# Windowed attention on eight cores: keys and values in their natural layout, two heads on the halves of the array, sums of weights as products

**Profiler page.** How to read it: one execution, slowest core, us unless ns; L and a number is a source line. 1 busy time by engine, 2 the same in 40 slices (tenths; PEclk the granted TensorE clock), 3 DMA queues, 4 the chain that set the end, 5 groups by cost and what they waited for, 6 DMA issues and landing times.

```text
span 1513.3 us, 23147 instructions; the slowest of 8 cores (1510.5 to 1513.3 us)
## 1 busy us (share of the span) xinstructions
PE 1439.8 (95%) x8317; PEld 788.5 (52%) x8317; DVE 626.2 (41%) x1191; ACT 388.3 (26%) x638; POOL 129.2 (9%) x202
## 2 busy tenths in 40 slices
PE   4788999999999988996999999999999999999999
PEld 1344555555555545553777555545555555555554
DVE  1324523522532276554666444465253252243225
ACT  3341011011011255664555222243101101100110
POOL 1001000000000006734000000000000000000000
PEclk9889999999999999998999999999999999999999
DMA  9706051051002232206111452205512304100005
GB/s 214 173 0 89 17 81 32 1 82 31 15 15 40 43 164 80 35 15 93 26 29 29 118 147 42 51 27 79 89 28 38 61 15 63 35 15 1 1 22 209
DMA packets 43727, 88.81 MB, mean 59 GB/s; under 512 B 25472, under 2 KB 27072, under 8 KB 42336
## 3 DMA queue, kind: packets, MB, share of 16 engines
q0 software_dynamic: 16464, 48.14, 19.9%
q1 hardware_dynamic: 27152, 39.18, 8.0%
HBM read 114.97 MB, written 18.38 MB: 88 GB/s over the span
## 4 chain that ended last, share of the span: by engine, by line
PE 92%; DVE 3%; ACT 2%; issue 2%; DMA 1%; POOL 0%; DVEq 0%; ACTq 0%; SPq 0%; POOLq 0%
PE ps L374 42%; PE ps L393 21%; PE ps L455 5%; PE ps L547 4%; PE ps L575 4%; PE ps L581 4%; PE ps L598 3%; DVE hT L763 2%; PE ps L558 2%; PE ps L356 1%; PE ps L516 1%; PE ps L480 1%; DMA X<-xin 1%; ACT rstd L635 1%; PE ps L442 1%
## 5 line engine op out<-in xcount | busy, mean ns | idle before, releaser
L374 PE MATMUL ps<-hT,ring 128*128 128x448 bf16 (+1 forms) x3520 | 662.0, 351 | 26.8 <-DVE hT L763 25.9
L374 PEld LDWEIGHTS ps<-hT,ring 128*128 128x128 bf16 x3520 | 347.1, 99 | 339.4 <-issue 43.5
L777 DVE TENSOR_TENSOR Abuf<-ps,sl 128x448 bf16<-128x448 f32 (+1 forms) x220 | 134.4, 611 | 528.0 <-PE ps L374 508.6
L393 PE MATMUL ps<-Abuf,Wo 128*128 128x448 bf16 (+1 forms) x1760 | 330.9, 347 | 0.0
L649 ACT ACTIVATE sl<-ps 128x448 bf16<-128x448 f32 (+1 forms) x220 | 117.3, 534 | 754.2 <-PE ps L374 753.9
L393 PEld LDWEIGHTS ps<-Abuf,Wo 128*128 128x128 bf16 x1760 | 172.2, 98 | 150.7
L796 DVE SCALAR_TENSOR_TENSOR X<-ps,X 128x448 f32<-128x448 f32 (+1 forms) x320 | 195.6, 611 | 118.4 <-PE ps L393 115.3
L982 POOL DMA_DIRECT2D ring<-wst x71 | 38.2, 541 | 1089.7 <-PE ps L374 767.2
L455 PE MATMUL ps<-hT,ring 128*128 128x448 bf16 (+2 forms) x480 | 93.8, 346 | 0.0
L763 DVE SCALAR_TENSOR_TENSOR hT<-X,colv,rstd 128x448 bf16<-128x448 f32 (+1 forms) x120 | 76.5, 669 | 26.0 <-ACT rstd L637 26.0
L455 PEld LDWEIGHTS ps<-hT,ring 128*128 128x128 bf16 x480 | 47.4, 99 | 38.7
(11 more groups left out here) (95 smaller groups left out, 782.2 us busy)
## 6 DMA issues: line engine op xcount, KB each, us to landing
ring<-wst POOLq DMA_DIRECT2D x63, 512.0 KB, 5.8
Wo<-wo POOLq DMA_DIRECT2D x12, 768.0 KB, 14.6
X<-xin SPq DMA_DIRECT2D x10, 896.0 KB, 31.2
xsp<-X SPq DMA_DIRECT2D x5, 1792.0 KB, 5.8
X<-xsp SPq DMA_DIRECT2D x5, 1792.0 KB, 18.8
y_out<-X SPq DMA_DIRECT2D x6, 896.0 KB, 3.6
ring<-wst POOLq DMA_DIRECT2D x8, 384.0 KB, 7.2
Wo<-wo POOLq DMA_DIRECT2D x4, 512.0 KB, 19.1
```

The costliest lines, as they stand in the source:

```text
L374: mm = T.matmul(ps[:, bk, 0:n], lhsT=w[:, kc, 128 * half:128 * half + 128], rhs=hT[:, kc, c0s[g]:c0s[g] + n], start=(kc == 0), stop=(kc == ...
L393: mm = T.matmul(ps[:, bk, 0:n], lhsT=Wo[qi % 2][:, jj, 128 * m:128 * m + 128], rhs=Abuf[:, jj, c0s[g]:c0s[g] + n], start=(jj == 0), stop=( ...
L777: V.tensor_tensor(out=Abuf[:, j - QUARTERS[qi][0], c0s[g]:c0s[g] + n], in0=ps[:, ffn_bank[f, kind, qi, a, b, 1], 0:n], in1=slt[i % 3][:, 0:n],
```

**Timings so far.**

| what | value |
|---|---|
| executions before | 1687.8 us median of 3 (1515.09 to 1802.6) |
| the profiled execution's own time | 1514.32 us |
| its span, slowest of 8 cores (1510.5 to 1513.3) | 1513.3 us |
| mean granted TensorE clock, all cores | 0.985 to 0.986 |
| busy over the span: TensorE (PE) / VectorE (DVE) / ScalarE (ACT) / GpSimd (POOL) | 95% / 41% / 26% / 9% |
| chain of work that ended last | PE 92%, DVE 3%, ACT 2%, issue 2%, DMA 1% |
| table loads on ScalarE in the whole span | 14, of which one in the attention stage |
| PE busy in 740 to 800 us, inside the attention stage | 60.0 of 60 us, clock 1.00 |

**Task.**

```
x = x + 0.5*SwiGLU_1(rmsnorm(x));  h = rmsnorm(x);  u,q,k,v,ga,gb = split(h @ w_in)
q = rmsnorm per head; k = rmsnorm per head        # 16 query heads, 2 key/value heads, head size 64
# a block of 64 queries reads its own 64 keys and the 128 before them (3 chunks of 64)
s = q . k / 8;  w = exp(s) / (sum(exp(s)) + exp(sink[head]));  yb = w @ v
ya = (multi-scale causal window means of u - u) @ pool_w * scale
x = x + (sigmoid(ga) * (ya @ w_pool_proj) + sigmoid(gb) * (yb @ w_attn_proj)) @ w_out
x = x + 0.5*SwiGLU_2(rmsnorm(x))                  # D = 1024, D_FF = 2816, bf16 products, f32 sums
# sample streams: 32 new frames each, 128 cached keys and values before them
```

**Patch.**

- Keys are stored once, two heads on the two halves of the partitions, and values once, frames on the partitions; both are written straight from PSUM by VectorE. The clearing, the spreading transfers and the diagonal copies are gone.
- The heads of the query buffer are reordered, so that head m and head 8+m share a column block, each on its half. A score product has 64 rows of contraction, and the two heads' products stand one after the other on the two halves of the array's rows.
- Two blocks of 64 queries make a pair: 17 pairs in 18 turns, the last pair being the sample streams. Each turn has three sets of exponentials (2 x 512 columns each).
- The values product has the values as weights and the exponentials moving, so it comes out with features on the partitions and there is no transpose. The sum of the weights is a product with ones of the same shape.
- The reciprocal of the sum is taken on ScalarE as Exp(-Ln(x)) over 2 x 512 columns, once per pair.
- Two or three gate steps stand between the pieces of a pair; gates, scores and sums take turns on three pairs of PSUM banks, and the values have two banks of their own.
- The last group's window map moves from before the stage into its first turn.

```diff
+GATES = [[0, 1]]
+for _p in range(1, NP + 1):                       # NP = 17
+    _n = GATES[-1][-1] + 1
+    GATES.append(list(range(_n, min(40, _n + (3 if _p in (3, 7, 11, 15) else 2)))))
...
+    for p in range(NP + 1):
+        gates = GATES[p]
+        turn += [("a", p, 0)] * (p < NP) + [("g", gates[0])]
+        turn += [("a", p, 1)] * (p < NP - 1) + [("g", x) for x in gates[1:2]]
+        turn += [("b", p)] * (p < NP) + [("d", p - 1) if p else ("y",)] + [("g", x) for x in gates[2:]]
+    turn_pair = {x: n % 3 for n, x in enumerate(turn)}
...
@@ TensorE: scores
-                for i in range(3):
                     for h in range(2):
-                        mm = T.matmul(ps[:, i, 256 * h:256 * h + 256],
-                                      lhsT=kT[:, h, x - 2 + i, :, :].rearrange("p a b -> p (a b)"),
-                                      rhs=qT[:, 4 * h:4 * h + 4, 64 * x - HALO:64 * x - HALO + 64], start=True, stop=True)
+                for h in range(2):
+                    mm = T.matmul(ps[:, bk + h, :], lhsT=kT[64 * h:64 * h + 64, k0:k0 + 128], rhs=q[h], start=True, stop=True)
...
+        def scores_rest(p):
...
+                for h in range(2):
+                    T.matmul(ps[0:64, bk + h, :], lhsT=kT[64 * h:64 * h + 64, k0:k0 + 64], rhs=q0[h], start=True, stop=True)
+                    mm = T.matmul(ps[64:128, bk + h, :], lhsT=kT[64 * h:64 * h + 64, k0 - 64:k0], rhs=q1[h], start=True, stop=True)
@@ TensorE: values and sums
-                        for i in range(3):
-                            mm = T.matmul(o, lhsT=pt[:, i, 256 * h + 128 * b2:256 * h + 128 * b2 + 128],
-                                          rhs=Vb[:, x - 2 + i, h, :, :].rearrange("k p e -> k (p e)"),
-                                          start=(i == 0), stop=(i == 2))
...
-            for b in range(nb_):
-                mm = T.transpose(out=psb[:, 5, 128 * b:128 * b + 128], in_=yt[:, b, :], identity=cb[:, 2, :])
...
+                for out, ones in ((6, False), (bk, True)):
+                    for u in range(2):
+                        for h in range(2):
+                            T.matmul(ps[64 * h:64 * h + 64, out + u, :],
+                                     lhsT=cb[:, 2, 0:64] if ones else Vt[:, p + u, 64 * h:64 * h + 64],
+                                     rhs=pt[u][:, h, :], start=True, stop=False)
+                for out, ones in ((6, False), (bk, True)):
+                    for u in range(2):
+                        r = slice(64 * u, 64 * u + 64)
+                        for h in range(2):
+                            mm = T.matmul(ps[64 * h:64 * h + 64, out + u, :],
+                                          lhsT=cb[r, 2, 0:64] if ones else Vt[r, p + 1 - u, 64 * h:64 * h + 64],
+                                          rhs=pt[2][r, h, :], start=False, stop=True)
...
@@ TensorE: order of a turn
+        for p in range(NP + 1):
+            gates = GATES[p]
+            if p < NP:
+                scores_block(p, 0)
+            gate(gates[0])
+            if p < NP - 1:
+                scores_block(p, 1)
+            for it in gates[1:2]:
+                gate(it)
+            if p < NP:
+                scores_rest(p)
+            if p:
+                attend(p - 1)
+            else:
+                take("y")
+                for c in (3, 2, 1, 0):
+                    pool_map(NG - 1, c)
+            for it in gates[2:]:
+                gate(it)
...
@@ ScalarE
+        def reciprocals(p):
+            d = rden[:] if p < NP - 1 else rden[:, 0, :]
+            act.wait_ge(DA, p)
+            S.activation(out=d, in_=d, func=AF.Ln).then_inc(*DL(p))
+            act.wait_ge(DL, p)
+            S.activation(out=d, in_=d, func=AF.Exp, scale=-1.0).then_inc(*DR(p))
...
+        for p in range(NP + 1):
+            gates = GATES[p]
+            if p < NP:
+                block_exps(p, 0)
+            if p >= 2:
+                reciprocals(p - 2)
+            tanh_a(gates[0])
+            if p < NP - 1:
+                block_exps(p, 1)
+            for it in gates[1:2]:
+                tanh_a(it)
+            if p < NP:
+                rest_exps(p)
+            for it in gates[2:]:
+                tanh_a(it)
+        reciprocals(NP - 1)
...
@@ VectorE
-                V.reciprocal(out=d_, in_=d_).then_inc(*DR(u, h))
...
+            V.tensor_tensor(out=o, in0=i, in1=esk[:].unsqueeze(1).unsqueeze(3).to_broadcast([128, 2, 8, n]),
+                            op=ALU.add).then_inc(*DA(p))
...
+            V.tensor_tensor(out=q, in0=o, in1=d, op=ALU.mult).then_inc(*QC(p))
...
@@ GpSimd and transfers
-        G.memset(kT[:], 0.0).then_inc(*KZ("k"))
-        G.memset(Vb[:], 0.0).then_inc(*KZ("v"))
...
-                for h in range(2):
-                    for p in range(2):
-                        Q.dma_start(out=kT[64 * p:64 * p + 64, h, ch0:ch0 + 7, p, :],
-                                    in_=ktm[g % 2][64 * h:64 * h + 64, :].rearrange("p (c q) -> p c q", q=64)).then_inc(*KSP[g](h, p))
...
```

More of the change, by code:

```diff
@@ L106, in mixer_steps, with pair_groups, v_tiles @@
             yield s[0], g, int(s[1:2] or 0), y
-UNITS = [("m", pc) for pc in range(2, NCH - 1)] + [("s", s) for s in range(2)]
-NU = len(UNITS)
+NP = 17
+GATES = [[0, 1]]
+for _p in range(1, NP + 1):
+    _n = GATES[-1][-1] + 1
+    GATES.append(list(range(_n, min(40, _n + (3 if _p in (3, 7, 11, 15) else 2)))))
+def pair_groups(p):
+    lo = HALO + 128 * p
+    return sorted({lo // GW, min(lo + 127, TOK - 1) // GW})
+def v_tiles(g):
+    t = C0[g]
+    out = []
+    while t < C0[g] + GW:
+        n = min(128 - t % 128, C0[g] + GW - t)
+        out.append((t, n, t % 128))
+        t += n
+    return out
 def program(counted):
@@ L325, in program @@
     ends = []
-    for kind, g, i, y in list(mixer_steps()) + [("", NG, 0, (NG - 1, c)) for c in (3, 2, 1, 0)]:
+    for kind, g, i, y in mixer_steps():
         for key, end in (((("y",) + y) if y else None, (YD,) + (y or ())),
-                         ((kind, g, i), {"k": (KN, g), "v": (VC, g), "u": (UC, g, i), "q": (QN, g, i), "": None}[kind])):
-            if key is None or end is None:
+                         ((kind, g, i), {"k": (KN, g), "v": (VC, g), "u": (UC, g, i), "q": (QN, g, i)}[kind])):
+            if key is None:
                 continue
@@ L337, in program @@
             n += 1
+    turn = []
+    for p in range(NP + 1):
[4 more added lines that the diff above has]
+    turn_pair = {x: n % 3 for n, x in enumerate(turn)}
+    turn_end = [(EX,) + x if x[0] in "ab" else (MT, x[1]) if x[0] == "g" else (DA, x[1]) if x[0] == "d" else (YD, NG - 1, 0)
+                for x in turn]
+    turn_empties = {x: turn_end[n - 3] if n >= 3 else None for n, x in enumerate(turn)}
     qk_steps = [(k, g, i) for k, g, i, _ in mixer_steps() if k in "kq"]
+    mix_last = {n % 6: ends[n] for n in range(len(ends))}
     qk_at = {s: n for n, s in enumerate(qk_steps)}
@@ L463, in pe_program, with take @@
         qk_stat(main_steps[-1])
[L464 to L471, removed]
-            else:
[L473 to L477, removed]
-                for i in range(3):
-                    for h in range(2):
-                        mm = T.matmul(ps[:, i, 256 * h:256 * h + 256],
-                                      lhsT=kT[:, h, x - 2 + i, :, :].rearrange("p a b -> p (a b)"),
-                                      rhs=qT[:, 4 * h:4 * h + 4, 64 * x - HALO:64 * x - HALO + 64], start=True, stop=True)
-                mm.then_inc(*SC(u))
-            else:
[L485 to L488, removed]
+        def take(*x):
+            if turn_empties[x]:
+                pe.wait_ge(*turn_empties[x])
+            return 2 * turn_pair[x]
@@ new lines, in queries, with cached_queries, scores_block @@
+        def queries(p, u):
+            lo = 128 * p + 64 * u
+            return [qT[64 * h:64 * h + 64, :, lo:lo + 64] for h in range(2)]
+        def cached_queries(s):
+            lo = TM - 64 + 32 * s
+            return [qT[64 * h:64 * h + 64, :, lo:lo + 32] for h in range(2)]
+        def scores_block(p, u):
+            bk = take("a", p, u)
+            if p < NP - 1:
+                for g in pair_groups(p):
+                    pe.wait_ge(QN, g, 7)
+                    pe.wait_ge(KN, g)
+                k0 = 128 * (p + u)
+                q = queries(p, u)
+                for h in range(2):
+                    mm = T.matmul(ps[:, bk + h, :], lhsT=kT[64 * h:64 * h + 64, k0:k0 + 128], rhs=q[h], start=True, stop=True)
+            else:
+                pe.wait_ge(CKI)
+                for s in range(2):
+                    q = cached_queries(s)
+                    for h in range(2):
+                        mm = T.matmul(ps[:, bk + h, 256 * s:256 * s + 256], lhsT=Kc[64 * h:64 * h + 64, s, :], rhs=q[h],
+                                      start=True, stop=True)
+            mm.then_inc(*SC("a", p, u))
@@ L527, in turn @@
[L527 to L532, removed]
-            for b in range(nb_):
```

(130 more changed lines are left out.)

328 lines of the change are left out of this document (103 added, 225 removed).

**Forecast.** ScalarE was to bound the attention stage: 147 us of turns plus 23 us make 170 us; starting about 10 us earlier, it ends 17 us later, and collisions and shape changes add perhaps 6 us, giving 1538 us, range 1500 to 1568 us.

**After the run.** The kernel now needs 3.2% more time.

The changed kernel takes 1564.47 us (median) against 1515.43 us before; the ratio of the comparable executions is 1.0324, 95% interval 1.0308 to 1.0339. It is slower by 49 us. Both medians are of six executions, of which two on either side were slowed by a lower clock on some cores; the ratio compares the others.

What follows compares the result with a forecast made beforehand.

Steps and rivals of the forecast that it cites:

- no change beyond 2%: Whole kernel: forecast of 1538 us counted as within 2%, chance 0.50; slower by over 2% had 0.39, faster 0.11.
- ScalarE becomes the bound, with two loads a turn: Attention stage: ScalarE takes over the bound from TensorE; Ln coming back each turn makes two table loads, 2.6 us.
- A turn of 9.8 us, and 170 us for the stage: Attention stage: ScalarE work of 9.5 us a turn, 9.8 with gaps; fifteen turns 147 us, the rest 23 us.
- TensorE would save 17 us, if products on halves and quarters run side by side: Attention stage: fewer streamed columns for scores, values and sums save about 17 us over 16 pairs; TensorE needs some 126 us.
- collisions of turns: Attention stage: collisions of turns and changes of the array's shape add perhaps 6 us together.
- An earlier start by 10 us: Start of attention stage: about 10 us earlier, as TensorE's 8.6 us wait for sample windows and key and value spreading go.
- The strongest ways out: Whole kernel: two alternatives to the forecast, one clearly faster at about 1488 us, one slower at about 1560 us.
- one table for Ln, Exp and Tanh: Attention stage: one table serves all three, ScalarE falls to about 7.2 us a turn, kernel about 1488 us.
- products that don't run side by side: Attention stage: TensorE streams 12,288 columns a pair, 34 us more than before, kernel about 1560 us.

**Why the prediction was wrong.**

**The main cause.** The forecast was 1538 us, a loss of 24 us, and no change beyond 2%; measured were 1564.5 us against 1515.4, a loss of 49 us. The stated range, 1500 to 1568 us, holds the measured time, but it doesn't fit the words beside it: 2% about 1514 us is 1484 to 1545 us. What made the kernel slower is the reciprocal on ScalarE as Exp(-Ln(x)), once a turn, which costs 56.6 us: with both activations left out the kernel took 1507.9 us. The larger part of that is its table loads, 34 of 1.28 us in the stage and one behind it, 34 more than before; with Exp in Ln's place, the same work without these loads, the kernel took 1519.5 us, 45.0 us less, about 9 us of which is the clock that came back with them. The size depends on what else is there: with Ln and Exp cut to one column the same loads cost only 18.7 us (1526.6 against 1507.9 us). Against the 56.6 us stands the one gain that the change does keep: the first gate product comes 10.1 us earlier.

**ScalarE becomes the bound, with two loads a turn.** The prediction expected this, and it was right. The trace after has the expected 34 loads of 1.28 us, and an exponential, Ln and Exp of 1.11, 1.06 and 1.06 us where 1.11, 1.1 and 1.1 were expected. The Trainium skill, "ScalarE: Activation LUTs", section "Table sets: the hidden batching unit", says that exp and tanh share one set and that ln stands in another one together with exp; the place of the loads, one ahead of Ln and one ahead of the next tanh, agrees. The same page, section "What ACT_TABLE_LOAD costs", gives 1283 ns for a load and about 1380 ns more for a drain at each switch. The first number agrees. The second doesn't show here: a load starts 0.03 us after the exponential before it has ended (765.79 and 765.82 us), Ln starts 0.01 us after the load (767.10 and 767.11 us), and taking away all 34 of them, 43.6 us by their records, gave 45.0 us, about 9 us of which is the clock.

**A turn of 9.8 us, and 170 us for the stage: the step that failed.** The prediction added up ScalarE's busy time over a turn with 2.2 gate steps, 9.5 us, put 0.3 us on it for gaps, and took 15 turns and 23 us for the rest; it put the clock at nothing. The mechanism was right, the size was not: the stage took 200.2 us. The 30 us between have three parts, told apart by a run that filled TensorE's wait in each turn with idle products, 90 in all, and took 1555.2 us.

- The clock: at least 9.5 us. The stage of that run is 190.7 us.
- The turns: 13 us. Fourteen turns from the third on take 10.7 us on average in that run, not 9.8. About 9 of the 13 us are the four turns with a third gate step: they take 12.2 us on average and the plain ones 9.9, where the prediction priced a third step at its tanh alone, 0.63 us. Plain turns of 9.9 us make 1 us, and the third turn (11.4 us) and the turns behind a third gate step (10.3 to 10.6 us) make 3 us, of which a part is still the clock.
- The first two turns and the end of the stage: 7.6 us. They take 40.4 us, where the prediction's figures leave 32.8; each of the last three Ln waits 0.3 to 2.4 us for its sum.

The turn was mis-sized because busy times of one engine were added, as if ScalarE could work without a break. It can't: the turn is a ring. The exponentials of the first block, a load, Ln, Exp, a load and tanh take 6.6 us on ScalarE, VectorE's multiplication and its delays 0.9 us, and TensorE's last scores, values, sums and next first scores 2.6 us, 10.0 us together in the turn read. In turns with two gate steps this is close to the 9.5 us of busy time by chance; a third gate step goes on top with its time on TensorE, and the turn takes some 12.2 us. The ring also explains the other runs: with Ln and Exp cut to one column it is 1.7 us shorter, and the turn went from 10.0 to 8.2 us; with the loads away it would be 7.4 us, about TensorE's own 7.3 us, and the turn went to 7.7 us.

**TensorE would save 17 us, if products on halves and quarters run side by side.** They do: four products on the four quarters start within 0.01 us, and the next product 0.34 us after them, where one after the other would take 0.86 us. The Trainium skill, "TensorE: Matmul & The Clock Gate", section "The mechanism", says the same of small products with different positions in the array, and the trace agrees. But the saving isn't there. With the reciprocal left out, TensorE bounds the stage and a turn with two gates takes 7.28 us, where the kernel before took 2 x 3.83 = 7.66 us for two steps (in its chain of waits, gate steps of 448 columns follow each other every 3.83 us). That is 0.38 us a pair and not the 1.09 us that the columns promise. 0.8 us of each turn goes with the changes of the product's shape, seven a turn: from start to next start each piece of one shape takes 0.10 to 0.13 us more than its columns, whatever the number of its products. The prediction had named these changes and put them, with collisions of turns, at 6 us in all; 0.8 us in each of 16 turns is 13 us. The Trainium skill, "TensorEngine Tiling (Array Packing)", section "Key Properties", says that a change of the tiling mode drains the engine; the trace agrees, with 0.10 to 0.13 us at each; no run takes a change away by itself. With the start and the end of the stage, at which TensorE waits, the stage without a reciprocal was 146.5 us long, longer than the 142.5 us of before.

**An earlier start by 10 us.** Right: 701.2 instead of 711.3 us. TensorE no longer stands still for 8.60 us ahead of the last window map, as scores and two gate steps now go in front of it. That is why the kernel without the reciprocal is faster than the one before, 1507.9 against 1515.0 us: its stage starts 10.2 us earlier and is 4.0 us longer.

**The strongest ways out.** The first, one table for Ln, Exp and Tanh and about 1488 us, did not happen, and it was also too low: without the loads the kernel takes 1519.5 us. The second, products that don't run side by side, did not happen either, though its 1560 us were near what came, which is luck; the 34 us more that it names would also make only some 1548 us, and the rest is not worked out. The clock was missing from the prediction. TensorE had no gaps in this stage, so its clock was taken as given; but once ScalarE is the bound, TensorE has a wait of 1.1 to 3.2 us in each turn, its clock falls to 0.50 behind some of them, and turns grow, one of 12.1 us to 14.8 us.

**What to carry to other kernels.**

- Where work moves from an engine that is busy without a gap to one with room, don't add up the busy time of the receiver; follow one round of the buffers through all engines. Its length is the turn. Work on it counts once the ring is longer than the old bound; until then it is hidden.
- An activation function that needs another table costs two loads each time it comes back between the others, 2.57 us a turn here. Before it is put into a loop, count the loads and see what stands behind them; the same activations with one table, which no longer give the reciprocal, took 45 of the 49 us back.
- A product counted by its columns is a lower bound. Small pieces of different shapes lost 0.8 us in a turn of 7.3 us here, about 0.12 us at each of seven changes of shape, and this was most of the saving.

**What the runs showed of the hardware.**

- VectorE's reciprocal is 5.4 times as long as its addition of the same size: 6.55 us against 1.22 us for 128 x 1,024 in f32, though for 128 x 4 the two are nearly alike (178 and 157 ns). The Trainium skill, "VectorE: DVE Perf Modes", section "First, the fixed hardware budget", says that reciprocal is an iterative division with a repeat count of 8; the page gives no time, and no run here shows what the factor of 5.4 is made of.
- 90 useless products made the kernel 9.2 us faster, as they kept the granted clock up: 0.96 against 0.92 over 700 to 900 us.
- A change of the product's shape took 0.10 to 0.13 us of TensorE, by the starts in the trace, as often as it came: seven times in a turn of 7.28 us.
- The order alone moved the time more than the work and its loads did, 67 against 56.6 us: Ln and Exp one gate step later within the turn, and VectorE's division with them, made 1631.4 us of 1564.5, of which a part is again the clock (0.79 against 0.91 in 720 to 840 us).
